# Index stage of a hybrid decoder step: operand halves made in the projection, gates taken in, units paired, and the sample recurrences placed in the mixing stage

## The edit

- **feature_projection** also writes the two halves of the last seven tiles: ACT a rounded copy of each chunk, DVE the difference, SP two stores of 1 MB a tile to a new scratch array `halves`. One buffer, in the room of acc, serves all seven.
- **stage_gates** and the load of constants cease as stages. Gates, flips and their stores stand inside stage_index; its flips use the index's PSUM banks, in four pieces copied by ACT. The masks are loaded at the head of the index, the kept arrays at its end.
- **stage_index** loads q and k as halves, k in four requests, q in seven pieces of 256 columns with four requests each. Units go in pairs: for each head, the item of one unit, then of the other. PSUM ring of six banks, relu ring of six buffers. The sample products (24, one every 12 items from item 16) take banks 6 and 7; pages are double buffered. The recurrences leave.
- **stage_attend** loads halves and splits nothing.
- **stage_decode** loses the norm and gates of the recurrences' rows.
- **stage_mix** takes the recurrences in a half of hn_all that it fills from turn 8 on: their loads ahead of the loop, 15 steps on POOL, a sum by DVE at the end of turns 0 to 6, their store at turn 7, the rows' norm and gates in turns 8 to 11.

Core of the diff:

```diff
@@ stage_feature_projection: SP, ACT, DVE, for the last seven tiles
                     sp.dma_start(A["a_fm"][i.t - NC], raw[:, i.u, 3:3 + NTOK]).then_inc(c_store[i.u], 16)
+                    sp.wait_ge(c_sub, 5 * (i.t - NC) + 5)
+                    for x in range(2):
+                        sp.dma_start(A["halves"][x, i.t - NC], half[:, x, 0:SEQ].bitcast(F32)).then_inc(c_half, 16)
...
+                        act.wait_ge(c_store[1], 16 * rounds)
+                        wait(act, c_half, 32 * (i.t - NC))
...
+                        if not conv:
+                            act.wait_ge(c_raw, 5 * i.t + c + 1)
+                            act.activation(half[:, 0, at:at + n], raw[:, i.u, 3 + at:3 + at + n],
+                                           ACT.Copy).then_inc(c_top, 1)
...
+                for t in range(NA):
+                    for c, (at, n) in enumerate(chunks):
+                        dve.wait_ge(c_top, 5 * t + c + 1)
+                        dve.tensor_tensor(half[:, 1, at:at + n], raw[:, (NC + t) % 2, 3 + at:3 + at + n],
+                                          half[:, 0, at:at + n].bitcast(F32), ALU.subtract).then_inc(c_sub, 1)
@@ stage_index: order of the items, SP, PE, ACT, DVE
-        sample_at = {len(units) * (b + 1) // (NB + 1): b for b in range(NB)}
+        items = [(n, h) for u in range(0, len(units), 2) for h in range(IH) for n in range(u, min(u + 2, len(units)))]
+        place = {item: at for at, item in enumerate(items)}
+        sample_at = {16 + 12 * j: j for j in range(3 * NB)}
...
+                def load_q(i):
+                    for r in range(P // ID):
+                        at = q_0 + i * PIECE
+                        sp.dma_start(q[bass.ts(r, ID), :, bass.ts(i, PIECE)].bitcast(F32),
+                                     A["halves"][r // 2, 4:6, :, at:at + PIECE].rearrange("t (h p) c -> p (t h) c", p=ID)
+                                     ).then_inc(c_q[i], 16)
...
+                load_q(0)
+                sp.dma_start(pt[:], A["page_table"]).then_inc(c_pt, 16)
...
+                load_q(1)
+                def pages(b):
+                    if b > 1:
+                        sp.wait_ge(c_smm, 3 * b - 4)
+                    for j in range(NPG):
...
+                        sp.dma_start(iks[:, b % 2, bass.ts(j, PAGE)], A["idx_pages"][page]).then_inc(c_pg, 16)
+                    sp.wait_ge(c_pg, 16 * NPG * (b + 1))
+                sp.wait_ge(c_pt, 16)
+                pages(0)
+                for i in range(2, QN // PIECE):
+                    load_q(i)
+                sp.wait_ge(c_tm, len(flips))
...
+                sp.wait_ge(c_gate, 1)
...
+                for b in range(1, NB):
+                    pages(b)
...
-                    pe.wait_ge(c_rel, n * IH)
-                    for c, (at, w) in enumerate(schunks):
-                        pe.matmul(ps[c][rows_of(b), 0:w], iqs[:, :, b], iks[:, at:at + w],
-                                  start=True, stop=True).then_inc(c_smm, 1)
-                    pe.wait_ge(c_srel, 3 * (b + 1))
+                    wait(pe, c_srel, j - 1)
+                    at, w = schunks[c]
+                    keys = iks[:, b % 2, at:at + w] if c < 2 else iko[:, b:b + 1]
+                    pe.matmul(ps[RING + j % 2][rows_of(b), 0:w], iqs[:, :, b], keys, start=True, stop=True
+                              ).then_inc(c_smm, 1)
...
-                            dve.wait_ge(c_acc, at)
-                            ins = dve.scalar_tensor_tensor(dst, rel[:, h % 4, 0:w], ws[:, b, h:h + 1], dst,
-                                                           ALU.mult, ALU.add)
+                        dve.wait_ge(c_acc, place[n, h - 1] + 1)
+                        ins = dve.scalar_tensor_tensor(dst, rel[:, at % RING, 0:w], ws[:, b, h:h + 1], dst,
+                                                       ALU.mult, ALU.add)
@@ stage_mix: SP, POOL, DVE
+        rec = Recurrences(s, [hn_all[:, i, SEQ // 2:SEQ] for i in range(6)])
+        total_at = {0: 0, 1: 2, 2: 4, 3: 7, 4: 9, 5: 11, 6: 13}
...
+                rec.load(sp, A)
...
+                    if t == 7:
+                        rec.store(sp, A)
+                        sp.dma_start(od, A["o_dn"].rearrange("(b h) d -> b h d", h=DH)).then_inc(c_ri, 16)
+                        sp.dma_start(yb, A["ys"]).then_inc(c_ri, 16)
+                    if t == 11:
+                        sp.wait_ge(c_rt, 1)
+                        sp.dma_start(A["mixT"][PT, :, 2:8, 0:NB], rT[:]).then_inc(c_ri, 16)
...
+            def _(pool):
+                for step in range(15):
+                    rec.work(pool, step)
...
                     scale_x2(t)
+                    if t in total_at:
+                        rec.total(dve, total_at[t])
+                    if t == 8:
+                        rows_in()
+                    if t == 9:
+                        rows_out()
+                    if t == 10:
+                        rows_copy()
                     if ok(t + 2):
                         gain_mix(t + 2)
```

More of the change, by code:

```diff
@@ L487 @@
 G_IW, G_BETA, G_DT, G_G, G_A = 0, 8, 12, 20, 24
[L490 to L562, removed]
@@ L1557, with stage_index @@
 NSEL = len(SEL) + 1
-def stage_index(nc, A, gates, masks, score):
+def stage_index(nc, A, gates, masks, qTs, score):
     with Scope(nc, "ix") as s:
@@ L1646, in _ @@
-                pe.wait_ge(c_khi, 2)
-                for n, (b, k0, w) in enumerate(units):
-                    if n in sample_at:
-                        sample(sample_at[n], n)
-                    for h in range(IH):
-                        at = n * IH + h
-                        wait(pe, c_rel, at - 7)
-                        if n == 0:
-                            pe.wait_ge(c_low, len(k_parts) + 2 * h + 2)
-                            pe.wait_ge(c_qhi, h + 1)
-                        pe.matmul(ps[h][:, 0:w], q[:, h, P * b - q_0:P * (b + 1) - q_0], k[:, k0:k0 + w],
-                                  start=True, stop=True).then_inc(c_mm, 1)
@@ new lines, in _ @@
+                pe.wait_ge(c_fm, 16)
+                pe.wait_ge(c_masks, 16)
+                for i, (c0, size) in enumerate(flips):
+                    for c in range(size):
+                        last = pe.transpose(ps[i][0:NB, bass.ts(c, P)], fm[:, c0 + c], m(M_ID))
+                    last.then_inc(c_flip, 1)
+                pe.wait_ge(c_tm, len(flips))
+                pe.wait_ge(c_k, 16 * P // ID)
+                loaded = 0
+                for at, (n, h) in enumerate(items):
+                    b, k0, w = units[n]
+                    need = (P * (b + 1) - q_0 - 1) // PIECE + 1
+                    if need > loaded:
+                        pe.wait_ge(c_q[need - 1], 16 * P // ID)
+                        loaded = need
+                    if at in sample_at:
+                        if sample_at[at] == 0:
+                            pe.wait_ge(c_fs, 16 * (IH + 3))
+                        sample(sample_at[at])
+                    wait(pe, c_rel, at - RING + 1)
+                    pe.matmul(ps[at % RING][:, 0:w], q[:, h, P * b - q_0:P * (b + 1) - q_0], k[:, k0:k0 + w],
+                              start=True, stop=True).then_inc(c_mm, 1)
@@ L1661, in _ @@
+                pe.wait_ge(c_rel, len(items))
                 for u in range(2):
@@ L1700, in _ @@
[L1700 to L1713 removed]
+                act.dma_start(fm[:], A["conv"][:, :, SEQ:NTOK].rearrange("c p b -> p c b")).then_inc(c_fm, 16)
@@ new lines, in _ @@
+                act.preload_act_table_set(LOG_EXP)
+                act.wait_ge(c_in, 32)
+                act.activation(eb[:], raw[:, :, 8:12], ACT.Exp, scale=-1.0)
+                act.activation(na[:], par[:, 12:24], ACT.Exp).then_inc(c_a, 1)
+                act.wait_ge(c_v, 2)
+                act.activation(e[:], e[:], ACT.Exp, scale=-1.0).then_inc(c_a, 1)
+                act.wait_ge(c_v, 4)
+                act.activation(l[:], w_[:], ACT.Ln).then_inc(c_a, 1)
+                for i, (c0, size) in enumerate(flips):
+                    act.wait_ge(c_flip, i + 1)
+                    act.activation(tm[:, c0:c0 + size].rearrange("b c p -> b (c p)"), ps[i][0:NB, 0:size * P],
+                                   ACT.Copy).then_inc(c_tm, 1)
@@ new lines, in _ @@
+                for at, (n, h) in enumerate(items):
+                    if at - 4 in sample_at:
+                        j = sample_at[at - 4]
+                        b, (to, size) = j // 3, schunks[j % 3]
+                        act.wait_ge(c_smm, j + 1)
+                        act.activation(rs[rows_of(b), b // 2, to:to + size], ps[RING + j % 2][rows_of(b), 0:size],
+                                       ACT.Relu).then_inc(c_srel, 1)
+                    w = units[n][2]
+                    act.wait_ge(c_mm, at + 1)
+                    wait(act, c_acc, at - RING + 1)
+                    act.activation(rel[:, at % RING, 0:w], ps[at % RING][:, 0:w], ACT.Relu).then_inc(c_rel, 1)
@@ L1947, in stage_attend @@
```

(2 more changed lines are left out.)

391 lines of the change are left out of this document (167 added, 224 removed).

## What the kernel has to compute

```python
hn = rms_norm(x, g_pre_mix)
(aq, ak, av, aqi, aki, awi, dqkv, dbeta, dalpha, dgate, sz, sxbc, sdt) = split_cols(hn @ w_in, IN_SIZES)
# indexer: 8 heads of 32; queries of 128, every causal key; the samples have 1024 paged keys and their own
dots  = einsum('bthd,bsd->bths', qi, ki_all) * 32 ** -0.5
score = einsum('bth,bths->bts', wi * 8 ** -0.5, relu(dots))
idx   = top_k(where(visible, score, -inf), min(256, L // 4))
o_a   = softmax(q @ gathered k) @ gathered v                      # 4 heads x 64
# gated DeltaNet (4 heads x 64): causal conv, SiLU, beta = sigmoid, g = -exp(a) softplus(.)
S_t = exp(g_t) (I - beta_t k_t k_t^T) S_{t-1} + beta_t k_t v_t^T ;  o_t = S_t^T q_t / 8
o_b = rms_norm(o) * g * silu(dgate)
# Mamba-2 (8 heads x 64, state 128)
h_t = exp(dt_t A) h_{t-1} + dt_t x_t B_t^T ;  y_t = h_t C_t + D x_t
o_c = rms_norm(y * silu(sz)) * g
x = x + rms_norm(concat(o_a, o_b, o_c) @ w_out)
x = x + rms_norm(cross_attention(rms_norm(x), 256 memory rows))
x = x + rms_norm((silu(conv3(hn @ w_gate)) * (hn @ w_up)) @ w_down)
```

## The kernel as it stood

| | us |
|---|---|
| median of three runs | 4620.71 |
| profiled execution | 4621.96 |
| its span | 4620.3 |
| PE busy | 3917.7 (85%) |
| DVE busy | 2059.6 (45%) |
| ACT busy | 1679.0 (36%) |
| POOL busy | 773.4 (17%) |

### Profiler output for the unedited kernel

How to read it: one execution, slowest core, us unless ns; L and a number is a source line. 1 busy time by engine, 2 the same in 40 slices (tenths; PEclk the granted TensorE clock), 3 DMA queues, 4 the chain that set the end, 5 groups by cost and what they waited for, 6 DMA issues and landing times. The chain is left out here.

```text
span 4620.3 us, 54564 instructions
## 1 busy us (share of the span) xinstructions
PE 3917.7 (85%) x20365; PEld 3280.5 (71%) x20365; DVE 2059.6 (45%) x3259; ACT 1679.0 (36%) x2864; POOL 773.4 (17%) x522
## 2 busy tenths in 40 slices
PE   8989994566788888499369998579999999889999
PEld 7889994222677777388365555379999999757676
DVE  3255512786799999797413444242122121221111
ACT  5522211555799999465102333121111111121110
POOL 0032211220344433210300000031121212000000
PEclk9999997555899999599659999689999999999999
DMA  3211124100111111310521111111111111142221
GB/s 114 88 55 69 69 77 110 37 4 31 43 45 44 32 45 31 76 29 12 164 107 46 46 55 46 51 44 57 38 56 38 56 48 46 43 177 86 65 86 52
DMA packets 176892, 279.35 MB, mean 60 GB/s; under 512 B 30252, under 2 KB 136660, under 8 KB 166204
## 3 DMA queue, kind: packets, MB, share of 16 engines
q1 hardware_dynamic: 165532, 262.36, 17.5%
q0 software_dynamic: 3328, 8.40, 0.6%
q10 hardware_dynamic: 7856, 6.36, 0.5%
HBM read 188.89 MB, written 88.86 MB: 60 GB/s over the span
## 5 line engine op out<-in xcount | busy, mean ns | idle before, releaser
L1843 ACT ACTIVATE sn_junk<-sc_score,sl_nfb 128x640 bf16<-128x640 f32 (+12 forms) x416 | 577.0, 1389 | 0.0
L3246 DVE TENSOR_SCALAR fu_acc<-fu_raw,fu_extra 128x2048 f32<-128x2048 f32 x22 | 28.3, 1286 | 741.7 <-ACT fu_up L3213 741.7
L156 PE MATMUL fu_p_g<-fu_hn_hi,fu_w_hi 128*128 128x412 f32 (+1 forms) x880 | 306.9, 349 | 20.1 <-POOL fu_w_lo L3200 20.1
L156 PE MATMUL fp_p_o<-fp_hn_hi,fp_w_hi 128*128 128x412 f32 (+1 forms) x840 | 294.6, 351 | 18.4 <-POOL fp_w_lo L482 18.4
L156 PE MATMUL fu_p_g<-fu_hn_hi,fu_w_lo 128*128 128x412 f32 (+1 forms) x880 | 309.0, 351 | 0.0
L156 PE MATMUL fu_p_u<-fu_hn_hi,fu_w_lo 128*128 128x412 f32 (+1 forms) x880 | 308.5, 351 | 0.0
L156 PE MATMUL fu_p_g<-all_hn_lo,fu_w_hi 128*128 128x412 f32 (+1 forms) x880 | 307.7, 350 | 0.0
L156 PE MATMUL fu_p_u<-all_hn_lo,fu_w_hi 128*128 128x412 f32 (+1 forms) x880 | 306.8, 349 | 0.0
L156 PE MATMUL fu_p_u<-fu_hn_hi,fu_w_hi 128*128 128x412 f32 (+1 forms) x880 | 306.0, 348 | 0.0
L156 PE MATMUL fp_p_o<-fp_hn_hi,fp_w_lo 128*128 128x412 f32 (+1 forms) x840 | 293.8, 350 | 0.0
L156 PE MATMUL fp_p_o<-h_hn_lo,fp_w_hi 128*128 128x412 f32 (+1 forms) x840 | 292.7, 348 | 0.0
(11 more groups left out here) (529 smaller groups left out, 8829.5 us busy)
## 6 DMA issues: line engine op xcount, KB each, us to landing
scratch_act<-fu_acc SPq DMA_DIRECT2D x22, 1088.0 KB, 4.9
fu_w<-in_w_gu SPq DMA_DIRECT2D x22, 1024.0 KB, 6.9
fd_a<-scratch_act SPq DMA_DIRECT2D x17, 960.0 KB, 5.9
scratch_conv<-fp_acc SPq DMA_DIRECT2D x14, 1028.0 KB
fp_w<-in_w_fm SPq DMA_DIRECT2D x21, 512.0 KB, 3.5
scratch_tm<-np_out SPq DMA_DIRECT2D x17, 524.0 KB, 2.7
np_x<-in_x SPq DMA_DIRECT2D x17, 512.0 KB, 4.0
fd_x<-scratch_x SPq DMA_DIRECT2D x17, 512.0 KB, 6.8
```

The costliest lines, as they stand in the source:

```text
L156: last = pe.matmul(out, a, b, start=k == 0, stop=k == n - 1)
L1843: act.activation(self.junk[0:p, j % 2, 0:w], src, ACT.Sign, bias=self.nfb[0:p, n:n + 1].bitcast(F32), accum_out=self.cnt[0:p, n:n + 1]).th ...
L3246: dve.tensor_scalar(a, raw[:, 2:2 + SEQ], taps(i.t, 2), None, ALU.mult)
```

## Measured

Run time went down by 3.3%.

The changed kernel takes 4466.42 us (median of four runs, 4457.06 to 4470.01), the kernel before 4618.3 in the same comparison: a ratio of 0.9668, 95% interval 0.9649 to 0.9686. Forecast were 4473 for the profiled execution, which took 4470.0 (the longest of the four), 4472 for the median, and a range of 4435 to 4530. The sum came out 3 us from the mark, but not because each term did.

| stage | before | after | change | forecast |
|---|---|---|---|---|
| feature projection, to its end | 492.1 | 498.1 | +6 | +7 |
| masks, gates, index | 401.2 | 234.8 | -166 | -168 |
| scan | 736.5 | 741.7 | +5 | 0 |
| attend | 339.2 | 329.7 | -10 | -3 |
| samples' attention, with its loads | 188.4 | 196.3 | +8 | -5 |

What follows compares the result with a forecast made beforehand. Stages stand behind barriers; in the index scores no engine is full, DVE busiest. 4622 + 7 (feature projection) - 168 (masks, gates, index) - 3 (attend) - 5 (decode) + 20 (mix) = 4473 us, 4472 against the median; range 4435 to 4530.

Steps and rivals of the forecast that it cites:

- its three parts: Index: head with masks and gates 98.2 to 18.5 us, scores 284.2 to 196, end staying 18.8; together -168.
- The pace of 0.67: Index scores: paired units let DVE's adds follow 0.67 us apart instead of 0.857, taking off 24 us.
- POOL's slowing of 22 us: Index scores: moving the recurrences out frees DVE's adds from 24 us of slowing by POOL, 22 of it counted.
- the stops: Index scores: PE, then DVE, stands behind late page batches, 5 + 11 = 16 us; at best 0, at worst 25.
- The rival that the adds keep their pace: Index scores: the wait as such, not the dependence, costs the time; 45 us come back, total 4518; chance 0.12.
- the two on loads and paging: Index: q's slow loads delay batch 1 by 31 us, 4504, chance 0.07; all eight page batches stall PE, 4553, chance 0.03.
- Samples' attention: Decode: the rows' gates leave from in front of the next weights' request, -5 us, between -2 and -7.
- Attend: Attend stage: POOL's split of k goes, but DVE's threshold work fills that time; -3 us, between 0 and -6.
- Mix: Mix stage: takes in the recurrences, +20 us from SP's stores, POOL beside DVE and extra loads.
- The stop at turn 8: Mix: SP's stores at t = 7 delay load_mix(10), 11 us plus 2 at PE's lower clock, 13; bounds 6 and 20.
- POOL beside DVE: Mix: POOL's recurrences and DVE's reduction cost 1 us a turn for six turns, 6 us; bounds 0 and 20.
- the rival built on the rule: Mix: two additions a turn wait out POOL operations, 19 us instead of 6, 7 more at t = 7; 4493, chance 0.10.

Runs made afterwards that it cites:

- unpaired: Changed kernel with items in the old order, one unit after another: index 280.0 us against 239.9, total 4506.8 us, ratio 0.9763.
- before_norec: Kernel before, without the recurrences' POOL steps, DVE sums and ACT scales in the index: 4580.5 us, ratio 0.9923.
- w_late: Changed kernel, SP asking for the samples' attention weights only when all key pages have landed: 4457.3 us, ratio 0.9652.
- before_w_early: Kernel before, SP asking for the samples' attention weights ahead of its wait for the gated rows: stage 196.1 us against 184.0, total 4630.0 us.
- attend_pool: Changed kernel with the old pair of POOL operations per block in attend, on spare buffers: stage 339.8 us against 334.1, total 4463.5 us, ratio 0.9669.

## Looking back

### Why the forecast was right, and where it was not

- **Feature projection**: +6 for +7. The two further stores follow the last one, at 743.80, 1.2 us behind it.
- **The index**: its three parts came at 19.8, 196.3 and 18.7 for 18.5, 196 and 18.8. The pace of 0.67, read from one step of the old trace, is the new pace, and unpaired shows that the pairing makes it; POOL's slowing of 22 us is 21.0 by before_norec. What was off inside cancelled: the stops came at 18.9 us on DVE for 16 (the 20 requests for q took SP 17.3 us, not the 9.3 of my rate of 0.47 a request; PE's first stop, 5 in my sum, was 2.31 and DVE did not feel it), the steps at 177.4 for 180. The rival that the adds keep their pace is out (my text gives no source for its 0.15 a step; unpaired's 40 us over 266 adds are 0.15 each), and so are the two on loads and paging beyond the one batch named.
- **Samples' attention**: the step that failed. I let SP's wait for the gated rows count as time "in front of the next weights" and booked its removal as a gain of 5. The trace of before showed what the wait did as well: the weights went out at 2323.89, after DVE's last product.

```profile
2314.66 2.56 DVE L3079 TENSOR_TENSOR dp_prod<-dp_K,dp_qb 128x2304 f32<-128x2304 f32 x1
2323.89 0.54 SPq L2949 DMA_DIRECT2D dp_wk<-in_w_xv  x1
```

  I did not ask what the earlier request would run into. It ran into the last key pages: +8 instead of -5, with 12 to 13 us of collision in w_late and before_w_early. The gain itself was there: with the weights behind the pages, w_late's 179.0 us are 5 below the 184.0 of the kernel before.
- **Attend**: -10 lay outside my 0 to -6. I priced the split of k and the first logits, and gave POOL's small operations in the turns no price at all; attend_pool gives it, some 5.
- **Mix**: +5 between these two executions, some +10 between the means (509.6 for the five kernels with the store in its old place, 499.9 for the three old ones), for +20. The stop at turn 8 was priced right: 12.96 us of PE, where the other turns have 1.4 to 2.7, for 11 more, and behind it sixteen products take 9.30 us instead of 7.13, at a mean granted clock of 0.76 (2540 to 2549), for the 2 at the lower clock. Moving it gave 10 to 12 back. POOL beside DVE was put at 6 and costs nothing that can be measured. Some of the rest is the clock, and chance: the first sixteen products of a turn take 7.13 us (in the kernel before at 2482.97, behind a stop of 1.74, with a granted clock of 1.00) or about 8.8 (at 2511.65, behind a stop of 2.46, with a mean of 0.83 from 2513 to 2520), and they took the longer time in seven turns of the old execution and in three of the new.
- **The reading behind that last price was wrong, though.** I read the row of seven adds in the earlier trace rows as all of them slowed a little, and said that the Trainium skill's rule on the shared port did not hold in whole instructions. Each relu that waits for a buffer starts as an add frees one, so the relus in the same old trace show the seven adds one by one (timeline of ACT, kernel before; the brackets hold the idle time):

```profile
966.73 0.60 ACT L1698 ACTIVATE ix_rel<-ix_p_d 128x512 f32<-128x512 f32 x1 [0.18 <-DVE sc_score L1742]
967.58 0.60 ACT L1698 ACTIVATE ix_rel<-ix_p_d 128x512 f32<-128x512 f32 x1 [0.26 <-DVE sc_score L1742]
968.44 0.60 ACT L1698 ACTIVATE ix_rel<-ix_p_d 128x512 f32<-128x512 f32 x1 [0.26 <-DVE sc_score L1742]
971.21 0.60 ACT L1698 ACTIVATE ix_rel<-ix_p_d 128x512 f32<-128x512 f32 x1 [2.18 <-DVE sc_score L1742]
974.00 0.60 ACT L1698 ACTIVATE ix_rel<-ix_p_d 128x512 f32<-128x512 f32 x1 [2.18 <-DVE sc_score L1742]
974.85 0.60 ACT L1698 ACTIVATE ix_rel<-ix_p_d 128x512 f32<-128x512 f32 x1 [0.26 <-DVE sc_score L1742]
975.70 1.09 ACT L1698 ACTIVATE ix_rel<-ix_p_d 128x512 f32<-128x512 f32 x2 [0.26 <-DVE sc_score L1742]
```

Of the six steps four are 0.86 us and two 2.8: two adds stood still through POOL's tensor_tensor operations of 2.67 and 2.70 us, and lost 1.9 each. Beside its tensor_scalar of 3.09 (964.73 to 967.82) only the first add was late: its relu starts 1.52 us after the add does (965.21), some 0.7 more than the 0.86 of the others, and the next two adds keep the pace. That makes up the 4.5 us between 10.40 and 5.89. The mix of the changed kernel shows the same for E (all engines' timeline, turn 4):

```profile
2417.56 1.21 DVE L2257 TENSOR_TENSOR mc_x<-mc_x,mc_yh 128x1024 f32<-128x1024 f32 x1
2418.30 2.68 POOL L635 TENSOR_TENSOR all_hn<-all_hn 128x1024 f32<-128x1024 f32 x1
...
2418.89 3.18 DVE L2279 TENSOR_TENSOR mc_E<-mc_E,mc_ri 128x1024 f32<-128x1024 f32 x1
...
2421.07 3.22 POOL L636 TENSOR_TENSOR all_hn<-all_hn,mc_rbc 128x1024 f32<-128x1024 f32 x1
...
2421.99 2.85 DVE L2261 TENSOR_SCALAR mc_yh<-mc_x,mc_st 128x1024 f32<-128x1024 f32 x1
...
2422.97 1.04 PE L2410 MATMUL mc_p_t<-all_masks,mc_E 128*128 128x128 f32 x8
```

E's scaling, 1.22 us alone, ends 2422.07, that is 1.09 us after POOL's 2.68 us end at 2420.98. That is the rule on the lock in the Trainium skill (SBUF — State Buffer, "Who interferes with whom"), and the trace agrees with it for POOL's tensor_tensor; for its tensor_scalar the measurement differs, as two of the adds above kept their pace beside it. DVE's next instruction, a tensor_scalar of 0.75 us in the turns without POOL's work, takes 2.85 beside POOL's next tensor_tensor. It cost nothing all the same: in the six turns E met such an operation each time (2.75 to 3.18 us), the sum ahead of it only once, and E still ended 0.9 to 2.6 us before PE's products on it. PE's waits for E are 10.1 us in both kernels, in the last two turns. So the rival built on the rule had the mechanism; its 19 us came from counting two meetings of 2.8 us a turn in front of PE, where there was mostly one of 1.5 to 2.0.
- **The total** came within 3 us by luck: collision (+13 beside the forecast) and spread of the scan (+5) were paid for by the mix (-15) and attend (-7).

### What to carry to other kernels

Before a wait is booked as a gain, ask what it held back and what that will meet: here seven weight loads met the last key pages and a gain of 5 us became a loss of 8; the same requests behind those pages give 13 back. Write the order of a queue by the time each transfer is wanted: three moves of requests, with no arithmetic touched, took another 40 us (by the ratios 0.9668 and 0.9582; the three stages together gave 42). And read a slowed group through the instructions that follow it one by one; a mean over seven can be four at full speed, one a little late and two that stood still.

### What was not expected of the hardware

Vector adds on the result before last overlap by 0.08 us, and a wait on the last result costs 0.11 us more than the instruction's length, in sum 0.19 us of 0.86; over 266 adds that was 40 us of the index (unpaired). Twenty requests for q in 1 KB runs took SP 17.3 / 20 = 0.87 us each behind a batch of pages, where the old index's took 0.47; why is not shown. And beside POOL's tensor_scalar of 3.09 us, unlike its tensor_tensor, only the first of DVE's two-input adds lost time, some 0.7 us.
